# Latent and cross attention: values as the held operand, results by features, probabilities scaled before their transpose

### Which function is being tuned?

```
# latent (MLA), 8 heads of 96 key features and 64 value features, 512 tokens, causal
o[h] = softmax(q[h] @ k[h].T + causal) @ v[h]          # 512x64 per head
# cross, 4 heads of 128 features, 512 tokens against 256 memory rows, no mask
o[h] = softmax(q[h] @ k[h].T) @ v[h]                   # 512x128 per head
merged += sigmoid(gate) * (concat_h(o) @ w_o)
```

### What does the change do?

The values become the held operand and the transposed probabilities the moved one, so the result comes out by features. In latent attention two heads form a pair (`together` is 2): their units alternate, and each head writes 64 of a bank's 128 partitions. One bank collects 4 blocks of tokens; it is copied to the high part by ScalarE and the rest is formed by VectorE, as the transposing stages did before, which are gone. Since the inverse sum is now along the free axis of the result, the probabilities are scaled by ScalarE in place before they are transposed, and the transposes wait for that. Scores use three banks in turn instead of four, values two instead of one. Latent attention has four buffers of transposed probabilities instead of two.

```diff
     def pe(self):
-            if self.unit(n - 4):
-                pe.wait_ge("emptied", self.tag, "turn", n - 4)
-                bank = c.fill(self.tag, "values", n - 4, bank=7)
-                for j in range(len(v)):
-                    mm = pe.e.matmul(bank[:, 0:v[j].shape[-1]], lhsT=c.pT[n % 2][:, j * P:(j + 1) * P], rhs=v[j],
-                                     start=(j == 0), stop=(j == len(v) - 1))
+            if self.unit(n - 4) and (n - 3) % self.together == 0:
+                pe.wait_ge("emptied", self.tag, "turn", n - 4)
+                self.values_pe(n - 3 - self.together)
             if self.unit(n - 3):
-                pe.wait_ge("exp", self.tag, n - 3)
+                pe.wait_ge("scaled", self.tag, n - 3)
...
-                bank = c.fill(self.tag, "scores", n, ring="scores")
+                bank = c.fill(self.tag, "scores", n, bank=2 + n % 3)
...
+    def values_pe(self, first):
+        c, pe = self.c, self.c.pe
+        f, block = first // self.all, first % self.all // self.together
+        if block == 0:
+            c.fill(self.tag, "values", f, bank=5 + 2 * (f % 2))
+        bank = c.slots[(self.tag, "values", f)]
+        some = [(first + e, self.units[first + e][2]) for e in range(self.together)]
+        chunks = len(some[0][1])
+        for j in range(chunks):
+            for e, (m, v) in enumerate(some):
+                dim = v[j].shape[-1]
+                mm = pe.e.matmul(bank[e * dim:(e + 1) * dim, block * P:(block + 1) * P], lhsT=v[j], rhs=self.turned(m)[:, j * P:(j + 1) * P],
+                                 start=(j == 0), stop=(j == chunks - 1))
+        mm.then_inc(*pe.tell("filled", self.tag, "values", f, block))
...
     def act(self):
-            if self.unit(n - 4):
-                ac.e.activation(dst, c.slots[(self.tag, "values", m)][:, 0:dst.shape[-1]], ACT.Copy,
-                                scale=self.stat(m)[:, 3:4]).then_inc(*ac.frees(self.tag, "values", m))
...
+            if self.unit(n - 2):
+                m, st, p = n - 2, self.stat(n - 2), c.probs[(n - 2) % 4][:, 0:self.keys(n - 2)]
+                ac.wait_ge("inverse_sum", self.tag, m)
+                ac.wait_ge("exp", self.tag, m)
+                ac.e.activation(p, p, ACT.Copy, scale=st[:, 3:4]).then_inc(*ac.tell("scaled", self.tag, m))
...
+            f = self.ended(n)
+            if f is not None:
+                ac.wait_ge("filled", self.tag, "values", f, NT - 1)
+                ac.e.activation(self.out(f)[0], c.slots[(self.tag, "values", f)][:, :], ACT.Copy).then_inc(*ac.tell("turned_high", self.tag, f))
...
     def dve(self):
+            if self.unit(n - 2):
+                ve.e.reciprocal(st[:, 3:4], st[:, 2:3]).then_inc(*ve.tell("inverse_sum", self.tag, m))
...
+                ve.e.tensor_tensor(lo, c.slots[(self.tag, "values", f)][:, :], hi.bitcast(F32),
+                                   ALU.subtract).then_inc(*ve.frees(self.tag, "values", f))
...
-                   for h in range(MH) for b in range(NT)]
+                   for pair in range(MH // 2) for b in range(NT) for h in (2 * pair, 2 * pair + 1)]
...
-        mo_turn = turn("mo turn", mo, 4, P, pair_out(mo4), mla.done(), mla.done(), pair=True)
-        P_.beside(mo_turn, 183, 184.3)
...
-        xo_turn = turn("xo turn", xo, 4, P, pair_out(xo4), cross.done(), mla_out.done(), pair=True)
-        P_.beside(xo_turn, 284.5, 292)
```

More of the change, by code:

```diff
@@ L1072, with __init__ @@
 class Attention(Stage):
-    def __init__(self, c, tag, units, out, ready, free):
-        self.c, self.tag, self.units, self.out, self.ready, self.free = c, tag, units, out, ready, free
+    def __init__(self, c, tag, units, together, out, pT, ready, free):
+        self.c, self.tag, self.units, self.together, self.out, self.pT, self.ready, self.free = c, tag, units, together, out, pT, ready, free
+        self.all = together * NT
         self.n = len(units) + 4
@@ L1090, in got, with ended, turned @@
         return self.c.slots[(self.tag, "scores", n)][:, 0:self.keys(n)]
+    def ended(self, n):
+        m = n - 4
+        return m // self.all if self.unit(m) and (m + 1) % self.all == 0 else None
+    def turned(self, n):
+        return self.pT[n % len(self.pT)]
+    def values_pe(self, first):
[12 more added lines that the diff above has]
+        mm.then_inc(*pe.tell("filled", self.tag, "values", f, block))
     def pe(self):
@@ L1094, in pe @@
         for n in range(self.n):
-            if self.unit(n - 4):
-                v = self.unit(n - 4)[2]
+            if self.unit(n - 4) and (n - 3) % self.together == 0:
                 pe.wait_ge("emptied", self.tag, "turn", n - 4)
-                bank = c.fill(self.tag, "values", n - 4, bank=7)
-                for j in range(len(v)):
-                    mm = pe.e.matmul(bank[:, 0:v[j].shape[-1]], lhsT=c.pT[n % 2][:, j * P:(j + 1) * P], rhs=v[j],
-                                     start=(j == 0), stop=(j == len(v) - 1))
-                mm.then_inc(*pe.tell("filled", self.tag, "values", n - 4))
+                self.values_pe(n - 3 - self.together)
             if self.unit(n - 3):
-                pe.wait_ge("exp", self.tag, n - 3)
+                pe.wait_ge("scaled", self.tag, n - 3)
                 bank = c.fill(self.tag, "turn", n - 3, bank=6)
@@ L1130, in act @@
                 ac.wait_ge("filled", self.tag, "turn", m)
-                if m > 1:
-                    ac.wait_ge("filled", self.tag, "values", m - 2)
-                ac.e.activation(c.pT[m % 2][:, 0:keys], c.slots[(self.tag, "turn", m)][:, 0:keys],
+                before = m - len(self.pT)
+                if before >= 0:
+                    ac.wait_ge("filled", self.tag, "values", before // self.all, before % self.all // self.together)
+                ac.e.activation(self.turned(m)[:, 0:keys], c.slots[(self.tag, "turn", m)][:, 0:keys],
                                 ACT.Copy).then_inc(*ac.frees(self.tag, "turn", m))
+            if self.unit(n - 2):
[3 more added lines that the diff above has]
+                ac.e.activation(p, p, ACT.Copy, scale=st[:, 3:4]).then_inc(*ac.tell("scaled", self.tag, m))
             if self.unit(n - 1):
@@ L1144, in act @@
                 c.values[("exp", self.tag, m)] = c.values[("emptied", self.tag, "scores", m)]
+            f = self.ended(n)
+            if f is not None:
+                ac.wait_ge("filled", self.tag, "values", f, NT - 1)
+                ac.wait_all(self.free)
+                ac.e.activation(self.out(f)[0], c.slots[(self.tag, "values", f)][:, :], ACT.Copy).then_inc(*ac.tell("turned_high", self.tag, f))
             yield
@@ L1150, in dve @@
         for n in range(self.n):
+            if self.unit(n - 2):
+                m, st = n - 2, self.stat(n - 2)
+                ve.wait_ge("exp", self.tag, m)
+                ve.e.reciprocal(st[:, 3:4], st[:, 2:3]).then_inc(*ve.tell("inverse_sum", self.tag, m))
             if self.unit(n - 1):
@@ L1158, in dve @@
                 if m > 7:
-                    ve.wait_ge("emptied", self.tag, "values", m - 8)
+                    ve.wait_ge("scaled", self.tag, m - 8)
                 ve.e.tensor_reduce(st[:, 0:1], got, AX.X, ALU.max, negate=True).then_inc(*ve.tell("top", self.tag, m))
[L1161 to L1164, removed]
+            f = self.ended(n)
+            if f is not None:
+                hi, lo = self.out(f)
+                ve.wait_ge("turned_high", self.tag, f)
+                ve.wait_all(self.free)
+                ve.e.tensor_tensor(lo, c.slots[(self.tag, "values", f)][:, :], hi.bitcast(F32),
+                                   ALU.subtract).then_inc(*ve.frees(self.tag, "values", f))
             yield
     def done(self):
-        return [("emptied", self.tag, "values", m) for m in range(max(0, len(self.units) - 4), len(self.units))]
+        return [("emptied", self.tag, "values", f) for f in range(len(self.units) // self.all)]
 class DifferenceAttention(Stage):
@@ L1804, in __init__ @@
         P_.products(qB_job, kB_job, vB_job)
-        mo = plain(C[0:4])
+        mo4 = two_parts(E[0:8:2], E[1:8:2])
         m_units = [(qhT[h][0:MQK, b * P:(b + 1) * P], khT[h][0:MQK, 0:(b + 1) * P], [vh[j][:, h * MV:(h + 1) * MV] for j in range(b + 1)], True)
-                   for h in range(MH) for b in range(NT)]
+                   for pair in range(MH // 2) for b in range(NT) for h in (2 * pair, 2 * pair + 1)]
         kv_in = [mark for job in kvb_jobs for mark in job.done()]
-        mla = Attention(c, tag("mla"), m_units, units_out(mo, MV),
+        mla = Attention(c, tag("mla"), m_units, 2, pair_out(mo4), plain(C[0:4]),
                         lambda n: [*kv_in, *turns[0].done(), *turns[2].done(), *((*turns[1].done(), *turns[3].done()) if n >= 4 * NT else ())],
@@ L1818, in __init__ @@
         kB_turn = turn("kB turn", kB, 4, P, lambda h: kTB[h], kB_norm.done(), mla.done())
-        mo4 = two_parts(E[0:4], E[4:8])
-        mo_turn = turn("mo turn", mo, 4, P, pair_out(mo4), mla.done(), mla.done(), pair=True)
```

(19 more changed lines are left out.)

### Where does the old version spend its time?

The page is one execution under the profiler, slowest core; times in us unless marked ns, Lnnn a source line. Parts: engine busy times, 40 slices in busy tenths (PEclk is TensorE's granted clock), DMA queues, the critical chain, the costliest instruction groups (busy, mean ns, idle before and its releaser), DMA issues.

```text
span 3540.6 us, 53675 instructions
## 1 busy us (share of the span) xinstructions
PE 3390.1 (96%) x22168; PEld 2776.5 (78%) x22168; DVE 2081.6 (59%) x3851; ACT 1332.0 (38%) x2476; POOL 65.5 (2%) x32
## 2 busy tenths in 40 slices
PE   7989999999999989999999999989899989899998
PEld 6777788888888777788888887767677678788887
DVE  6776753644447767744544459654666689664344
ACT  4465543333325566443332323212333233232222
POOL 0000000000000000000000000000000033000000
PEclk9999999999999999999999989999899999999999
DMA  4221223333333221223333333225211324243332
GB/s 137 78 67 48 60 73 107 100 93 98 95 115 103 85 60 49 66 78 114 95 96 100 96 109 82 86 71 160 60 30 34 120 65 134 82 135 96 95 97 88
DMA packets 353818, 315.22 MB, mean 89 GB/s; under 512 B 11348, under 2 KB 281812, under 8 KB 353576
## 3 DMA queue, kind: packets, MB, share of 16 engines
q1 hardware_dynamic: 352712, 309.56, 29.3%
q10 hardware_dynamic: 864, 2.23, 0.2%
HBM read 288.15 MB, written 23.59 MB: 88 GB/s over the span
## 4 chain that ended last, share of the span: by engine, by line
PE 80%; DVE 12%; ACT 4%; issue 3%; DMA 1%; POOL 0%; SPq 0%; DVEq 0%; ACTq 0%; POOLq 0%
PE banks L528 13%; PE banks L530 13%; PE banks L529 13%; PE banks L427 9%; PE banks L429 8%; PE banks L428 8%; DVE weights_r L368 2%; PE banks L3247 2%; PE banks L628 1%; PE banks L1113 1%; PE banks L1100 1%; ACT weights_high_r L361 1%; PE banks L1204 1%; PE banks L2375 1%; PE banks L2671 1%
## 5 line engine op out<-in xcount | busy, mean ns | idle before, releaser
L368 DVE TENSOR_TENSOR weights_r<-weights,weights_high_r 128x1024 fp32r<-128x1024 f32 (+3 forms) x520 | 605.2, 1171 | 358.8 <-ACT weights_high_r L361 357.9
L528 PE MATMUL banks<-h_T_hi,weights_high_r 128*128 128x512 f32 (+2 forms) x1904 | 758.6, 398 | 14.9 <-issue 4.0
L530 PE MATMUL banks<-h_T_hi,weights_r 128*128 128x512 f32 (+2 forms) x1904 | 736.6, 387 | 0.0
L529 PE MATMUL banks<-h_T_lo,weights_high_r 128*128 128x512 f32 (+2 forms) x1904 | 736.0, 387 | 0.0
L361 ACT ACTIVATE weights_high_r<-weights 128x1024 fp32r<-128x1024 f32 (+3 forms) x520 | 510.7, 993 | 363.0 <-DMA weights<-in_w_mlp 213.5
L528 PEld LDWEIGHTS banks<-h_T_hi,weights_high_r 128*128 128x128 f32 x1904 | 360.9, 190 | 105.8 <-issue 33.2
L530 PEld LDWEIGHTS banks<-h_T_hi,weights_r 128*128 128x128 f32 x1904 | 360.7, 189 | 72.3
L529 PEld LDWEIGHTS banks<-h_T_lo,weights_high_r 128*128 128x128 f32 x1904 | 361.1, 190 | 69.4 <-issue 3.9
L427 PE MATMUL banks<-weights_high_r,h_T_hi 128*128 128x512 f32 (+3 forms) x704 | 291.6, 414 | 10.6 <-ACT cellsX L577 6.0
L429 PE MATMUL banks<-weights_high_r,h_T_lo 128*128 128x512 f32 (+3 forms) x704 | 267.7, 380 | 0.0
L428 PE MATMUL banks<-weights_r,h_T_hi 128*128 128x512 f32 (+3 forms) x704 | 267.0, 379 | 0.0
(11 more groups left out here) (568 smaller groups left out, 5409.3 us busy)
## 6 DMA issues: line engine op xcount, KB each, us to landing
weights<-in_w_in SPq DMA_DIRECT2D x182, 512.0 KB, 3.8
weights<-in_w_mlp SPq DMA_DIRECT2D x128, 512.0 KB, 3.9
weights<-in_ffn_w_in SPq DMA_DIRECT2D x44, 512.0 KB, 3.8
weights<-in_w_out SPq DMA_DIRECT2D x24, 512.0 KB, 3.7
weights<-in_ffn_w_down SPq DMA_DIRECT2D x22, 512.0 KB, 3.6
weights<-in_w_mem_kv SPq DMA_DIRECT2D x16, 512.0 KB, 3.7
weights<-in_w_diff_o SPq DMA_DIRECT2D x16, 512.0 KB, 3.7
weights<-in_w_mla_o SPq DMA_DIRECT2D x8, 512.0 KB, 3.4
```

The costliest lines, as they stand in the source:

```text
L368: ve.e.tensor_tensor(self.part(c.w_raw_r, u), self.part(c.w_raw, u), self.part(c.w_high_r, u).bitcast(F32), ALU.subtract).then_inc(*ve.tel ...
L528: pe.e.matmul(out, lhsT=wh[:, k, :], rhs=hi[k][:, cols], start=(k == 0), stop=False)
L529: pe.e.matmul(out, lhsT=wh[:, k, :], rhs=lo[k][:, cols], start=False, stop=False)
L530: mm = pe.e.matmul(out, lhsT=wl[:, k, :], rhs=hi[k][:, cols], start=False, stop=(k == self.chunks - 1))
```

### What were the times without the change?

| what | value |
| --- | --- |
| time, median of 3 | 3539.04 us (3538.19 to 3542.22) |
| the profiled execution, its own time | 3541.87 us |
| its span | 3540.6 us |
| TensorE busy, granted clock | 3390.1 us (96%), 0.982 |
| VectorE busy | 2081.6 us (59%) |
| ScalarE busy | 1332.0 us (38%) |
| chain that ended last, by engine | PE 80%, DVE 12%, ACT 4%, issue 3%, DMA 1% |

### Did it help?

Run time stayed within half a per cent, up by 0.33%.

The changed kernel takes 3551.96 us (median of 7 executions, 3548.31 to 3557.17), the kernel before 3539.04 us beside it: a ratio of 1.0033, with a 95% interval of 1.0022 to 1.0044. It is 12.9 us slower. The profiled execution took 3548.31 us, less than the median, so its trace shows only part of that.

What follows compares the result with a forecast made beforehand. TensorE was taken to bound the kernel where the change acts. From 3539.0 us, 7.6 for the dropped turns and 5 for the values were subtracted, giving 3526.4, so about 3527 us, range 3511 to 3540.

Steps and rivals of the forecast that it cites:

- TensorE bounds the kernel: Attention stretches: TensorE busy 95.96 of 101 us (latent), 110 of 110 (cross); a dropped group gains about its own length.
- The dropped turns: End of both attentions: result transposes go, saving 3 us (latent) and 1.8 (cross) per layer; 3.8 after 1 us back.
- The wait for the bank that two engines free: Bank of values, freed by ScalarE and VectorE passes before two later turns may use it: costs 1 us back.
- The values: Value products, 160 records per layer: each could fall from 0.11 to about 0.09 us, 2.5 us per layer, 5 in all.
- the switch to the next work: TensorE, between products and small groups: fewer switches, counted as nothing.
- The scaling mostly fits on ScalarE: Probability scaling adds 32 and 16 ScalarE passes per layer, replacing scaled copies; with 61.05 of 101 us busy, mostly fits.
- The way to the other side: Latent steps: TensorE waits 0.4 us for scaling in each of 36, both layers; 29 us, near 3555 us; slower: 0.11.

### Why was the prediction wrong?

It forecast 3527 us, faster; the kernel became 12.9 us slower. Two causes stand behind that. First, TensorE's waits in the two latent stages took back all that the change saves: its idle time there grew from 5.0 and 4.6 us to 16.5 and 14.7. Of that idle time 12.3 and 12.0 us are waits for the scaling, which stands between exponential and transposes, with VectorE's reciprocal moved ahead of the next maximum. With both of these undone (the scaling left out, the old order on VectorE) the kernel took 3539.69 us instead of 3551.96, 12.3 us less. Second, TensorE's program became 168 instructions shorter, and the untouched second block lost about 7 us by that alone: 44 idle transposes put ahead of the kernel before cost 9.2 us (3546.31 against 3537.13), and 168 idle instructions given back to the changed kernel took its loss from 12.9 to 5.4 us (3545.09 against 3539.71). A kernel with both causes undone was not run.

Point by point:

- **TensorE bounds the kernel, so what it sheds is gained.** True where it happened: 15.9 us of its busy time went. But a stage at 95.96 of 101 us is not safe from new waits. In the same stretch ScalarE was busy for 61.05 and VectorE for 70.02 of 101 us, in fixed order and waiting for each other.
- **The dropped turns, 3.8 us per layer.** The turns gave 3.0 us behind latent attention, as was counted, and 1.9 in cross attention, where 1.8 was said. The wait for the bank that two engines free is there too, within the stage: 1.9 us in layer 0 and 1.2 in layer 1, where 1 was said.
- **The values, 2.5 us per layer.** Near in size, by luck: 160 records times the 0.02 us that was named would be 3.2, and two terms were off in opposite directions. Between the starts of the group and of TensorE's next work, medians before were 0.17, 0.39, 0.62 and 0.83 us per unit of 1 to 4 blocks, 4.02 us for the two heads of all four; now a pair takes 0.37, 0.59, 0.81 and 1.03 us where no wait follows, and starts 0.1 us late, 3.2 us. Times four pairs: 3.3 us per layer. The longest group, of the changed kernel:

```profile
354.84 1.09 PE L1112 MATMUL banks<-cellsC,cellsM 128*64 128x128 f32 x16
...
355.87 0.33 PE L1126 MATMUL banks<-identity,probabilities 128*128 128x128 f32 x1
```

  Four records more cost 0.22 us, 0.055 each, where one cost 0.11 before and 0.09 was forecast. The halves do run together: in the trace two of these records start within 0.01 us of each other, and the next two 0.11 us later. What the halved record gains is mostly lost again around the group, in the late start and in the switch to the next work, which were counted as nothing. The Trainium skill says of matmuls that fill only a part of the array that they can be placed in tiles of it and run concurrently (TensorE: Matmul & The Clock Gate, Part 3: Packing small matmuls); the trace agrees, with these 0.055 us.
- **The scaling mostly fits on ScalarE.** This is the step that failed. ScalarE's busy time did fit (65.58 of 101 us), but a share of busy time says nothing of a chain. The stage grew by 9.2 us in layer 0 and by 8.0 in layer 1, where the values alone save 3.3 each; TensorE is seen waiting 12.3 and 12.0 us for the scaling there. The way to the other side that was named, a wait of 0.4 us in each of 36 steps, 14.4 us per layer, was what happened, with 0.33 us in place of 0.4. That its 3555 us lies so near the 3552 measured is in part luck, since about 7 us of the loss lie in the second block.
- **What the waits are made of.** Not the division by itself: with a constant as the scale and no wait for the reciprocal, the first block was as late as with the whole change (6.1 us). Taking the pass out shortened the first block by 5.6 us, and the old order of VectorE on top of that by 8.9 us more (4.3 and 8.0 by the medians). In the new order the maximum of one unit stands behind the reciprocal of the last, which waits for the last exponential, so maxima and exponentials of neighbouring units run one after the other. With the scaling moved one step later, the old order of VectorE, and all work done, the first block came out level with the kernel before.
- **What scaling and order do not explain.** With both undone TensorE still stands idle for 11.3 and 10.3 us in the two latent stages, about 6 us more than before in each; 7.6 us of it in each stage are waits for ScalarE's copy of the transposed probabilities (line 1145). Less than half of the added idle time went with the two.
- **The second block was not in the sum at all.** Nothing in it changes but the place of its instructions in the queue. Between two of its products, 268.8 us apart in the kernel before, it takes 275.1 us in the changed kernel and 269.6 with the instructions put back.

Open: even without the scaling and with the old order the first block gained 8.5 us in the profile, not the 16.4 that the three savings add up to (2 x (3.0 + 1.9 + 3.3)); and up to 5.1 of the 8.5 may be the clock, since TensorE stood at the lower level, which is half the speed, for 10.2 us less than in the kernel before's profile. What is missing is seen as the waits for the copy; whether the values that go by pairs, the three score banks or the later start of other work make them was not tried: undoing the pairing alone was not run. Nor is it shown why the place in the queue matters so much. Shifts by other amounts were not run, and a stop beside a load, seen twice where a load starts every few us, is an example, not a sum. Part of the loss goes with the clock: the kernel with 44 transposes ahead was granted 0.9814 in the mean of 11 executions, the kernel before 0.9826 in 23; among the latter those granted 0.984 took 3534.0 us and those granted 0.980 took 3545.1, so about 3 of the 9.2 us may be this (an estimate from these numbers). Whether the shift lowered the clock or chance did is not shown.

### What carries over to other kernels?

A pass put between two links of a pipeline is priced by the order of the queues it joins: write down, for one step, which engine waits for which, and see whether a result of one unit now stands ahead of work on the next. A stage whose bounding engine is 95% busy can still lose more to such a wait than the engine saves. And when a change takes instructions out of a long program, measure it also with as many idle instructions put ahead of it, or a loss in code that was never touched will be booked to the change.

### What did the runs show of the hardware?

The place of TensorE's instructions in its queue moves this kernel by 7 to 9 us. The queue is loaded in packets of 16384 bytes, 177 of them before and 176 after; the traces hold 45348 and 45180 of TensorE's instructions, so about 256 to a packet. The two kernels that stood alike against those packets in the second block (the changed one, 168 instructions shorter, and the one before with 88 instructions more, 256 apart) both lost there. The Trainium skill gives the same blocks, 16 KiB or 256 instructions, and holds the cost of crossing one for mostly hidden (Runtime: NRT & Kernel Launch, Instruction fetch mechanics). The sizes agree with the trace. The 9.2 us of the shifted kernel, over 177 loads, do not say that a crossing is dear; they say that the place of the blocks is not free in this kernel. Whether they are the cost of crossings no run here shows.
